# Five small reorderings in a two-layer hybrid decoder step: two load orders, a bank wait, seven slices ahead of the second query tile, and the order of the last steps

## The chip, the core and the metric

The kernel runs on one core of one Trainium2 chip. The metric is the time of one execution on the device in microseconds; the runs of a kernel are given by their median. The profile comes from one execution of its own, whose engines are TensorE (PE, with its weight loads as PEld), VectorE (DVE), ScalarE (ACT), GpSimd (POOL) and SyncE (SP, which here only issues DMAs). All instructions are placed by hand: each engine runs its own list in order, and semaphores tie the lists together.

## What is computed

One inference step of two layers for a prompt of 512 tokens and 8 single-token samples, 520 tokens in all, in fp32. Layer 0 mixes a pooling branch and an mLSTM, layer 1 is a sparse attention with 16 query heads in 4 kv groups. The parts that matter here are the two output projections with their residual adds, the gate projection of layer 1, its window and selected attention, and the final norm:

```python
y = jnp.einsum('bte,ed->btd', jnp.concatenate([y_pool, y_m], axis=-1), w_out)   # layer 0, 2048 x 2048
return x + y
...
proj = jnp.einsum('btd,de->bte', h, w_in)                    # layer 1; its 48 gate columns are the gate tile
gate = jax.nn.sigmoid((gts + b_gate)).reshape(B, T, N_HEADS, 3)
o = gate[..., 0:1] * o_c + gate[..., 1:2] * o_s + gate[..., 2:3] * o_w
y = jnp.einsum('bte,ed->btd', o.reshape(B, T, NSA_W) * jax.nn.silu(z), w_out)   # layer 1
...
y_prompt = rmsnorm(xp, final_g)
```

## The kernel before

**Tiles.** Every projection is cut into tiles of 128 output columns, numbered 0 to 145 through the whole kernel. `w_raw` (WR) and the split weights `w_hi` (WH) and `w_lo` (WL) have two slots, chosen by the tile's parity. An fp32 product is made of three products of halves: hi x hi, hi x lo, lo x hi. ScalarE makes a high part by a copy that rounds, and GpSimd or VectorE the low part by subtraction. `project` (L442) runs a tile over 16 slices of the contraction, for two halves of 260 tokens: six matmuls per slice. `w_split` counts the tiles whose weights are split, `proj_done` the tiles that TensorE has finished, and `proj_read[parity]` the tiles of a parity whose PSUM banks have been emptied.

**Output projections.** `out_pe`, `out_dve`, `out_act` and `out_sp` are the four engines' parts of one of them, r = 0 for layer 0 and r = 1 for layer 1. Tiles 0 to 3 are plain (`project`). The other twelve form six pairs; a pair is computed with seven products of quarter size (Strassen's scheme; `quick_product`, L670) of 24 matmuls each, from the four weight blocks that `load_pair` fetches, 512 KB each. For a product VectorE forms a sum of blocks where one is needed (`quick_sum`, L606 to L616), ScalarE makes its high part (`quick_hi`, L597), VectorE its low part (`quick_lo`, L624), TensorE waits for that, and VectorE joins results in PSUM (`quick_join`, L642 to L646; the seventh product waits for the third join). In between VectorE empties finished tiles and adds the residual (`empty`, L715), ScalarE squares them (L815), VectorE adds the squares (L720). `t_lo` counts the low parts that VectorE makes in the opening of the stage: the two lead tiles' weights (`lead_lo`, L704) and four token blocks (L698). In layer 0 the lead splits are the first and second of them, in layer 1 the first and fourth (`LO_TURN`). The first pair's blocks overwrite what these splits read, so `load_pair` waits for them. `out_sp` also issues the residual loads: `residual(i)` waits until tiles 2i - 2 and 2i - 1 are emptied, since the two buffers of `x_res` hold two tiles. In layer 0 the call `late()` between residual(0) and residual(1) stores the last mLSTM states (L1041).

**Gate tile.** Tile 73, 48 columns, is computed by `gate_tile` (L459) behind layer 0's output projection, in 32 turns of three matmuls: 14 slices of the first 260 tokens, 14 of the second, then the last two slices of both. VectorE's low parts of the residual stream (`xg_lo`, L536) release the turns one by one. They stand in VectorE's list as 14 for the first half, `empty(7, 0)` (tile 71), 7 for the second half, `empty(7, 1)` (tile 72), 9 more, and two additions of squares. Then follow `norm_pe` (L488), which needs these additions, and the first tile of layer 1. Tile 73 uses banks 2 and 3; tile 71 has banks 6 and 7, tile 69 had banks 2 and 3.

**Attention.** Each of the four kv groups has 14 projection tiles. Its last four, the z tiles, are spread over the 16 query tiles n of the attention: TensorE turns the probabilities of tile n (L1576, waits for the exponentials, `at_exp`), computes the scores of tile n + 1 (L1503), then some slices of a z tile, and then the value products (L1601 to L1609). Meanwhile VectorE takes the maxima of tile n + 1 (L2330 to L2333) and ScalarE its exponentials (L1853). `cuts` says how the 16 slices of a z tile are spread over its four query tiles.

**End.** After the last pair VectorE empties tile 144 (`empty(7, 0)`) and the two halves of tile 145 (`last_half`, L804 and L807). ScalarE squares (L815), weighs by the final gain (L820), and loads the table of the square root (L476). TensorE turns three blocks, sums the squares per token (L1632, L1633), and turns the rest (L1645, L1647); ScalarE and VectorE scale in turn blocks of 512 columns into rows (L1913, L2475), and SyncE writes them out, row tiles 3, samples, 0, 1, 2, in two DMAs of 1024 columns each.

Of the kernel before, what the change touches and what calls it, by code (L numbers as in the profile page):

```python
# [17 lines left out]
ACT = mybir.ActivationFunctionType  # L18
# [3 lines left out]
P = 128  # L22
D = 2048
KT = D // P
TP, NS = 512, 8
# [173 lines left out]
def trunk(nc, I, O):  # L199
    ctx = ExitStack()  # L200
    with ctx:
# [248 lines left out]
        def gate_tile(pe, t):  # L450


            pe.wait_ge(S["w_split"], t.n + 1)
            pe.wait_ge(proj_read[t.p], t.m)
            turns = [(k, c) for c, ks in enumerate((AHEAD, G1_ORDER[:14])) for k in ks] + [(k, c) for k in (14, 15) for c in (0, 1)]
            for at, (k, c) in enumerate(turns):
                pe.wait_ge(S["h_ready"], 2 * KT + (at + 1 if at < 28 else 29 + (at - 28) // 2))
                for x, (w, h) in enumerate(((WH, HH), (WH, HL), (WL, HH))):
                    mm = nc.tensor.matmul(PS[0:48, 2 * t.p + c, 0:HALF], lhsT=w[:, t.w, k, 0:48],  # L459
                                          rhs=h[:, k, c * HALF:(c + 1) * HALF],  # L460
                                          start=(at in (0, 14) and x == 0), stop=(k == KT - 1 and x == 2))
            mm.then_inc(S["proj_done"], 1)
# [244 lines left out]
        def out_dve(dve, own, r, base, late=None):  # L707
# [50 lines left out]
            for i in range(N_QUICK):  # L758
# [18 lines left out]
                if i < N_QUICK - 1:  # L777
# [5 lines left out]
                    quick_lo(dve, own, after, 2)  # L783
            empty(7, 0)
            if r == 0:
                for x, k in enumerate(G1_ORDER[:14]):
                    xg_lo(dve, own, 14 + x, k, hi_half)
                    if x == 6:
                        empty(7, 1)
                for x, k in enumerate(G1_ORDER[14:]):  # L790
                    xg_lo(dve, own, 28 + x, k)
                add_squares(7, 0)
                add_squares(7, 1)
            else:
                last_half(dve, own, 1)
                add_squares(7, 0)

        def last_half(dve, own, c):

            half, last = slice(c * HALF, (c + 1) * HALF), Pair(1, N_QUICK - 1)  # L800
            if c == 0:
# [3 lines left out]
                                    ).then_inc(proj_read[1], 1)  # L805
            dve.wait_ge(proj_read[1], N_TILES // 2 + 1 - c)
            nc.vector.tensor_scalar(XR[:, 0, half], XY[:, KT - 1, half], PR[:, R_GF + KT - 1:R_GF + KT], None, ALU.mult  # L807
                                    ).then_inc(S["fin_x"], 1); own.done("fin_x")

        def out_act(act, own, r, base):  # L810
# [56 lines left out]
            if r == 0:  # L867
# [11 lines left out]
                xg_hi(act, own, 15)  # L879
            else:  # L880
                square(7, 0)
                weigh(7, 0)
                table(own, ACT.Sqrt)

# [20 lines left out]
        def out_sp(sp, r, base, nxt, late=None):  # L905
# [10 lines left out]
            if late is not None:  # L916
                late()
            residual(1)
            load_pair(sp, Pair(r, 0))
            for i in range(N_QUICK):  # L920
# [41 lines left out]
        def _(sp):  # L962
# [204 lines left out]

            for x, i in enumerate(ROWS):
                for a in range(2):
                    sp.wait_ge(S["fin_act"], 2 * x + a + 1)  # L1170
# [4 lines left out]
                    elif a:  # L1175
                        sp.dma_start(O["y_sample"][:, 0], YSROW[0:NS]).then_inc(S["y_out"], 16)
            for name, n in (("y_out", 16 * (2 * NT + 1)), ("row_out", 16 * 20), ("row_smp", 16 * 24), ("row_first", 64), ("win_out", 16 * 33), ("c_out", 64 * NS),
                            ("st_out", 192), ("v_saved", 80), ("m_out", 64),
# [5 lines left out]
        def _(pe):  # L1184
# [195 lines left out]
            for g in range(4):  # L1380
# [186 lines left out]
                for n in range(16):  # L1567
# [12 lines left out]

                    cuts = (4, 9, 12, 14, 16) if jj == 0 else (0, 4, 9, 14, 16)
                    if n == 0:
                        project(pe, Tile(A_BASE, 10, g, 14), part=(4, 8), bank=2)
                        cmp_turn()
                        project(pe, Tile(A_BASE, 10, g, 14), part=(8, 9), bank=2)
                    else:
# [924 lines left out]
```

## Time and profile before

| what | value |
|---|---|
| median of three runs | 2144.17 us (2143.68 to 2144.45) |
| profiled execution, its own time | 2143.44 us |
| its span, first to last instruction | 2140.6 us |
| TensorE busy | 2104.0 us, 98% of the span |
| VectorE, ScalarE, GpSimd busy | 52%, 36%, 29% |
| mean granted clock of TensorE | 0.996 |
| DMA, mean over the span | 131 GB/s |

The span leaves 2.8 us of the execution's time outside, at its start and end. Busy time of TensorE is modelled with overlap and says little by itself. More is said by the waits in its timeline, which a number in brackets shows behind a row: how long the engine stood idle before that row's first instruction, and what ended it.

### The profile page before, as it was taken

Reading aid. Unit: us, or ns where it says so; the run is one execution under the profiler, and the core shown is the slowest. Engines: PE = TensorE matmul, PEld = TensorE weight load, DVE = VectorE, ACT = ScalarE, POOL = GpSimd, SP = SyncE. Lnnn points to the kernel's source line nnn. Section 1 sums busy time; section 2 is a strip of 40 time slices with the busy share of each in tenths; the row PEclk is TensorE's granted clock in tenths of the full one; section 3 lists DMA queues with packets and bytes.
Section 4 is the critical chain, followed back from the end, with each engine's and each line's share of the span. In section 5 each row is a group of like instructions: output and inputs, shape, how many; then the busy total and the mean of one; then the engine's idle time right before and its main releaser. Section 6 shows DMA issues by size and latency. Waiting matters only on the chain.

```text
span 2140.6 us, 43258 instructions
## 1 busy us (share of the span) xinstructions
PE 2104.0 (98%) x17683; PEld 2000.5 (93%) x17683; DVE 1107.9 (52%) x2036; ACT 771.8 (36%) x1091; POOL 618.8 (29%) x472
## 2 busy tenths in 40 slices
PE   8999999999999999999999999999999999999998
PEld 7999999989999899999998998999998998999998
DVE  6423325135252378885246532664336642568886
ACT  5312124233232353463234322442234422346554
POOL 2444543424434230004330243114331242212000
PEclk9999999999999999999999999999999999999999
DMA  7333555537456334546554345353544246351444
GB/s 260 93 93 95 166 156 127 182 107 202 132 118 199 109 107 128 145 138 198 147 135 109 101 114 144 99 144 82 152 117 135 80 116 167 87 136 51 127 126 135
DMA packets 455626, 281.43 MB, mean 131 GB/s; under 512 B 19608, under 2 KB 446168, under 8 KB 454131
## 3 DMA queue, kind: packets, MB, share of 16 engines
q1 hardware_dynamic: 455435, 278.73, 46.4%
q8 instruction: 139, 2.28, 0.5%
q14 instruction: 52, 0.43, 0.1%
HBM read 249.87 MB, written 45.99 MB: 138 GB/s over the span
## 4 chain that ended last, share of the span: by engine, by line
PE 91%; DVE 6%; ACT 1%; issue 1%; DMA 1%; SPq 0%; DVEq 0%; ACTq 0%
PE ps L442 60%; PE ps L670 11%; PE ps L1503 3%; PE ps L1601 2%; PE ps L1576 2%; PE ps L1605 2%; PE ps L1402 1%; PE ps L1537 1%; DVE h_lo L536 1%; PE ps L1328 1%; PE ps L1427 1%; PE ps L1272 1%; DVE h_lo L552 1%; PE ps L1255 1%; PE ps L1337 1%
## 5 line engine op out<-in xcount | busy, mean ns | idle before, releaser
L414 POOL TENSOR_TENSOR w_lo<-w_raw,w_hi 128x512 fp32r<-128x512 f32 (+1 forms) x468 | 618.6, 1353 | 1340.3 <-ACT w_hi L398 999.2
L442 PE MATMUL ps<-h_hi,w_hi 128*128 128x260 f32 x3840 | 802.6, 290 | 5.5 <-DVE h_lo L552 5.4
L442 PE MATMUL ps<-h_hi,w_lo 128*128 128x260 f32 x3840 | 773.7, 283 | 0.0
L442 PE MATMUL ps<-h_lo,w_hi 128*128 128x260 f32 x3840 | 772.4, 283 | 0.0
L442 PEld LDWEIGHTS ps<-h_hi,w_hi 128*128 128x128 f32 x3840 | 596.4, 189 | 29.3 <-issue 17.0
L442 PEld LDWEIGHTS ps<-h_hi,w_lo 128*128 128x128 f32 x3840 | 592.0, 188 | 0.0
L442 PEld LDWEIGHTS ps<-h_lo,w_hi 128*128 128x128 f32 x3840 | 591.3, 188 | 0.0
L398 ACT ACTIVATE w_hi<-w_raw 128x2048 fp32r<-128x2048 f32 x108 | 205.9, 1907 | 534.2 <-PE ps L442 515.1
L520 DVE TENSOR_TENSOR scratch<-ps,rstd 128x520 f32<-128x520 f32 x48 | 33.6, 700 | 266.0 <-PE ps L442 265.4
L1853 ACT ACTIVATE scratch<-ps,scratch 128x128 f32<-128x128 f32 (+3 forms) x128 | 66.4, 524 | 127.1 <-DVE scratch L2333 126.7
L670 PE MATMUL ps<-h_hi,w_hi 128*128 128x260 f32 x384 | 108.4, 282 | 0.4 <-DVE w_lo L624 0.4
L670 PE MATMUL ps<-h_lo,w_hi 128*128 128x260 f32 x384 | 108.4, 282 | 0.0
L670 PE MATMUL ps<-h_hi,w_lo 128*128 128x260 f32 x384 | 108.3, 282 | 0.0
L1840 ACT ACTIVATE rstd<-ps 64x520 f32<-64x520 f32 x24 | 14.5, 603 | 207.2 <-PE ps L442 207.2
L1503 PE MATMUL ps<-scratch 128*128 128x128 f32 (+3 forms) x256 | 80.0, 435 | 0.0
L670 PE MATMUL ps<-quick_ab,w_hi 128*128 128x260 f32 x384 | 71.6, 288 | 3.6 <-DVE w_lo L624 3.6
L670 PEld LDWEIGHTS ps<-h_hi,w_hi 128*128 128x128 f32 x384 | 72.3, 188 | 0.6 <-DVE w_lo L624 0.6
L670 PEld LDWEIGHTS ps<-h_lo,w_hi 128*128 128x128 f32 x384 | 72.3, 188 | 0.0
L670 PEld LDWEIGHTS ps<-h_hi,w_lo 128*128 128x128 f32 x384 | 72.2, 188 | 0.0
L2300 DVE TENSOR_TENSOR scratch<-ps,scratch 128x520 f32<-128x520 f32 x16 | 11.2, 700 | 113.8 <-ACT rstd L1841 113.8
L2218 DVE COPY scratch<-ps 128x512 f32<-128x512 f32 x32 | 22.1, 692 | 80.8 <-PE ps L1402 75.4
L670 PEld LDWEIGHTS ps<-quick_ab,w_hi 128*128 128x128 f32 x384 | 60.2, 192 | 3.8 <-DVE w_lo L624 3.8
(412 smaller groups left out, 2663.8 us busy)
## 6 DMA issues: line engine op xcount, KB each, us to landing
w_raw<-in_w_in SPq DMA_DIRECT2D x113, 1024.0 KB, 5.6
w_raw<-in_w_out SPq DMA_DIRECT2D x48, 512.0 KB, 5.3
scratch<-in_cache_kv_sel SPq DMA_DIRECT2D x256, 64.0 KB, 1.9
scratch<-in_cache_kv_win SPq DMA_DIRECT2D x128, 128.0 KB, 2.5
scratch<-in_cache_kv_cmp SPq DMA_DIRECT2D x256, 64.0 KB, 1.9
out_kvw_s<-in_cache_kv_win SPq DMA_DIRECT2D x24, 512.0 KB
x_scratch<-xy SPq DMA_DIRECT2D x2, 4160.0 KB, 14.3
x_res<-x_scratch SPq DMA_DIRECT2D x32, 260.0 KB, 2.8
```

What stands on the lines that cost most here:

```text
L398: nc.scalar.activation(WH[:, t.w, :, n], WR[:, t.p, :, n], ACT.Copy).then_inc(S["w_hi"], 1); own.done("w_hi")
L414: ins = nc.gpsimd.tensor_tensor(WL[:, t.w, k:k + 4, 0:n], WR[:, t.p, k:k + 4, 0:n], WH[:, t.w, k:k + 4, 0:n].bitcast(F32), ALU.subtract)
L442: mm = nc.tensor.matmul(PS[0:m, bank + c, 0:HALF], lhsT=w[:, t.w, k, 0:m], rhs=h[:, k, c * HALF:(c + 1) * HALF], start=(at == 0 and x == 0 ...
L520: ins = nc.vector.tensor_tensor(halves(out), ps2(t), halves(RS[:]), ALU.mult)
L536: nc.vector.scalar_tensor_tensor(HL[:, k, part], XY[:, k, part], PR[:, R_G1 + k:R_G1 + k + 1], HH[:, k, part].bitcast(F32), ALU.mult, ALU. ...
L670: mm = nc.tensor.matmul(PS[:, bank, 0:HALF], lhsT=w[:, a, kk], rhs=h[:, y], start=(x in (0, 1, 3) and y == 0 and z == 0), stop=(y == 7 and ...
L1503: mm = M(PS[:, r, 0:(i + 1) * P], lhsT=qt[:, jj, i * P:(i + 1) * P], rhs=kT[:, r, 0:(i + 1) * P], start=True, stop=True)
L1576: mm = T(PS[:, 4 + r, s * P:(s + 1) * P], pr[:, 2 * (n % 2) + r, s * P:(s + 1) * P], ident)
L1601: M(PS[:, to, 0:P], lhsT=pt[:, 0, s * P:(s + 1) * P], rhs=vr[:, 0, s * P:(s + 1) * P], start=(s == 0), stop=(s == i))
L1605: M(PS[:, to, P:2 * P], lhsT=pt[:, 1, s * P:(s + 1) * P], rhs=vr[:, 1, s * P:(s + 1) * P], start=False, stop=(s == i), skip_group_check=True)
L1853: ins = A(pr[:, 2 * (n % 2) + r, 0:L], PS[:, r, 0:L], ACT.Exp, bias=S1["st"][:, 4 + n % 2, r:r + 1], scale=SCALE, accum_out=S1["st"][:, n ...
L2218: CP(pt[:, 1], PS[:, 7, :]).then_inc(S["d_kb"], 1); own.done("d_kb")
```

## The change

It has six parts. In `out_sp` the first pair's four blocks are issued before residual(1) instead of behind it, in both layers. `gate_tile` waits for one emptied tile of its parity less (tile 69 instead of tile 71). In the attention's first z tile of each group the slices go 7, 3, 1, 1 to the first four query tiles instead of 5, 3, 2, 2 (four slices lie ahead of the loop in both). At the end, ScalarE loads the table of the root before it squares tile 144 rather than behind the weighing; VectorE takes the sum of tile 145's second half ahead of `empty(7, 0)`; and the last row tile leaves in four DMAs of 512 columns, each of which waits for the one engine that made its columns.

```diff
             pe.wait_ge(S["w_split"], t.n + 1)
-            pe.wait_ge(proj_read[t.p], t.m)
+            pe.wait_ge(proj_read[t.p], t.m - 1)
...
-            empty(7, 0)
+            if r == 1:
+                last_half(dve, own, 1, lambda: empty(7, 0))
+            else:
+                empty(7, 0)
...
             else:
-                last_half(dve, own, 1)
                 add_squares(7, 0)
...
-        def last_half(dve, own, c):
+        def last_half(dve, own, c, between=None):
...
             dve.wait_ge(proj_read[1], N_TILES // 2 + 1 - c)
+            if between is not None:
+                between()
...
             else:
+                table(own, ACT.Sqrt)
                 square(7, 0)
                 weigh(7, 0)
-                table(own, ACT.Sqrt)
...
             residual(0)
             if late is not None:
                 late()
+            load_pair(sp, Pair(r, 0))
             residual(1)
-            load_pair(sp, Pair(r, 0))
...
             for x, i in enumerate(ROWS):
+                if x == NT:
+                    for kk in range(4):
+                        sp.wait_ge(S["fin_dve" if kk % 2 else "fin_act"], 2 * x + kk // 2 + 1)
+                        c = slice(kk * 512, (kk + 1) * 512)
+                        sp.dma_start(O["y_prompt"][0, i * P:(i + 1) * P, c], YROW[:, i, c]).then_inc(S["y_out"], 16)
+                    continue
...
-                    cuts = (4, 9, 12, 14, 16) if jj == 0 else (0, 4, 9, 14, 16)
+                    cuts = (4, 11, 14, 15, 16) if jj == 0 else (0, 4, 9, 14, 16)
                     if n == 0:
                         project(pe, Tile(A_BASE, 10, g, 14), part=(4, 8), bank=2)
                         cmp_turn()
-                        project(pe, Tile(A_BASE, 10, g, 14), part=(8, 9), bank=2)
+                        project(pe, Tile(A_BASE, 10, g, 14), part=(8, 11), bank=2)
```

SyncE's list at the opening of layer 0's output projection, before. `x_res` rows are residual loads, `out_c_s` the stores of the states, and the `w_raw` rows of 128x8x128 the blocks of a pair.

```order
L911 DMA x_res<-x_scratch 128x520 [waits proj_read1]
L911 DMA x_res<-x_scratch 128x520 [waits proj_read0]
L1041 DMA out_c_s<-scratch 128x2x256 [waits m_cn] x8
L911 DMA x_res<-x_scratch 128x520 [waits proj_read1]
L911 DMA x_res<-x_scratch 128x520 [waits proj_read0]
L565 DMA w_raw<-in_w_out 128x8x128 [waits t_lo] x4
```

The same place now:

```order
L915 DMA x_res<-x_scratch 128x520 [waits proj_read1]
L915 DMA x_res<-x_scratch 128x520 [waits proj_read0]
L1045 DMA out_c_s<-scratch 128x2x256 [waits m_cn] x8
L565 DMA w_raw<-in_w_out 128x8x128 [waits t_lo] x4
L915 DMA x_res<-x_scratch 128x520 [waits proj_read1]
L915 DMA x_res<-x_scratch 128x520 [waits proj_read0]
```

The four blocks have passed one pair of residual loads. In layer 1 the same rows move in the same way, without the stores between.

TensorE's list in a group's attention, from the third query tile's transposes (L1576) over the fourth's scores (L1503) to the turning back of the second (L1526), before:

```order
L1576 MATMUL ps<-c_common,scratch 128x128 [waits at_exp]
L1576 MATMUL ps<-c_common,scratch 128x128 x5
L1503 MATMUL ps<-scratch 128x512 x2
L442 MATMUL ps<-h_hi,w_hi 128x260 x2
L442 MATMUL ps<-h_lo,w_hi 128x260 x2
L442 MATMUL ps<-h_hi,w_lo 128x260 x2
L442 MATMUL ps<-h_hi,w_hi 128x260 x2
L442 MATMUL ps<-h_lo,w_hi 128x260 x2
L442 MATMUL ps<-h_hi,w_lo 128x260 x2
L1526 MATMUL ps<-c_common,scratch 128x128 [waits at_cb]
```

The same place now, with the lines' new numbers:

```order
L1586 MATMUL ps<-c_common,scratch 128x128 [waits at_exp]
L1586 MATMUL ps<-c_common,scratch 128x128 x5
L1513 MATMUL ps<-scratch 128x512 x2
L442 MATMUL ps<-h_hi,w_hi 128x260 x2
L442 MATMUL ps<-h_lo,w_hi 128x260 x2
L442 MATMUL ps<-h_hi,w_lo 128x260 x2
L1536 MATMUL ps<-c_common,scratch 128x128 [waits at_cb]
```

One slice of two is left here, and likewise one query tile further on; both stand now ahead of the second query tile's transposes, behind the slice that was there.

## Rows read from the trace of the kernel before

**Rows 1.** The page: the span, and the chain that ended last by engine.

```profile
span 2140.6 us, 43258 instructions
...
PE 91%; DVE 6%; ACT 1%; issue 1%; DMA 1%; SPq 0%; DVEq 0%; ACTq 0%
```

**Rows 2.** Timeline of TensorE: start, duration, line, tiles, count, [idle before <-releaser].

```profile
828.76 0.39 PE L670 MATMUL ps<-h_hi,w_hi 128*128 128x260 f32 x1 [0.42 <-DVE w_lo L624]
...
835.48 0.80 PE L670 MATMUL ps<-quick_ab,w_hi 128*128 128x260 f32 x2 [3.58 <-DVE w_lo L624]
...
959.15 0.42 PE L459 MATMUL ps<-h_hi,w_hi 128*48 128x260 f32 x1 [3.88 <-issue]
...
973.58 1.15 PE L488 MATMUL ps<-rstd,c_common 128*128 128x260 f32 x4 [0.20 <-DVE rstd L720]
...
1125.73 0.66 PE L1576 MATMUL ps<-c_common,scratch 128*128 128x128 f32 x4 [1.09 <-ACT scratch L1853]
```

**Rows 3.** Timeline of SyncE's issues in the opening of layer 0's output projection.

```profile
804.59 2.46 SPq L1041 DMA_DIRECT2D out_c_s<-scratch  x3
...
815.17 6.53 SPq L911 DMA_DIRECT2D x_res<-x_scratch  x2
821.75 4.31 SPq L565 DMA_DIRECT2D w_raw<-in_w_out  x4
```

**Rows 4.** Timeline of VectorE in the first pair.

```profile
831.68 1.23 DVE L606 TENSOR_TENSOR w_unsplit<-w_raw 128x1024 f32<-128x1024 f32 x1 [2.97 <-DMA w_raw<-in_w_out]
...
849.78 0.44 DVE L646 TENSOR_TENSOR ps<-ps,scratch 128x260 f32<-128x260 f32 x1
```

**Rows 5.** Landing times of the blocks (L565), then of the residual loads (L911).

```profile
DMA to landing us min/median/max: 3.6/5.3/8.0
...
DMA to landing us min/median/max: 2.5/2.8/9.8
```

**Rows 6.** Timeline of ScalarE ahead of the first product.

```profile
825.24 0.64 ACT L815 ACTIVATE scratch<-xy 128x520 f32<-128x520 f32 x1 [3.19 <-DVE xy L715]
826.32 1.06 ACT L597 ACTIVATE w_hi<-w_raw 128x1024 fp32r<-128x1024 f32 x1 [0.44 <-DMA w_raw<-in_w_out]
```

**Rows 7.** TensorE by stretches: length, busy (matmuls), granted clock, DMA share, GB/s.

```profile
835.40:839.90 4.50, 4.42 (x24) 0.63 0.07 9
...
848.56:851.44 2.88, 2.88 (x26) 1.00 0.46 129
```

**Rows 8.** Stretches: length, busy PE, PEld, DVE, ACT, POOL, clock, DMA.

```profile
780.00:787.00 7.00, 4.27 (x34) 3.85 (x32) 6.83 (x6) 1.96 (x4) 5.63 (x4) 1.00 0.02 6
...
1125.70:1130.90 5.20, 5.17 (x37) 4.64 (x38) 2.99 (x10) 1.62 (x5) 0.00 (x0) 1.00 0.00 0
1130.90:1137.60 6.70, 6.70 (x71) 5.38 (x70) 4.35 (x12) 1.94 (x5) 0.00 (x0) 1.00 0.05 14
```

**Rows 9.** Timelines of VectorE and ScalarE, opening of layer 1's output projection.

```profile
1990.65 0.70 DVE L715 TENSOR_TENSOR xy<-ps,x_res 128x520 f32<-128x520 f32 x1
...
2002.17 1.06 ACT L597 ACTIVATE w_hi<-scratch 128x1024 fp32r<-128x1024 f32 x1 [3.69 <-PE ps L442]
```

**Rows 10.** Timelines of GpSimd and VectorE around the gate tile.

```profile
953.44 3.01 POOL L414 TENSOR_TENSOR w_lo<-w_raw,w_hi 128x192 fp32r<-128x192 f32 x4 [167.81 <-ACT w_hi L398]
...
963.50 8.56 DVE L536 SCALAR_TENSOR_TENSOR h_lo<-xy,params,h_hi 128x260 fp32r<-128x260 f32 x9
972.09 1.44 DVE L720 TENSOR_TENSOR rstd<-rstd,scratch 128x520 f32<-128x520 f32 x2
```

**Rows 11.** Timeline of ScalarE: the end of the fourth query tile's exponentials.

```profile
1137.24 0.20 ACT L1853 ACTIVATION_READ_ACCUMULATOR scratch<-ps,scratch 128x1 f32 x1
```

**Rows 12.** The end: timelines of TensorE and SyncE, and the last stretch.

```profile
2124.51 0.35 PE L1632 MATMUL ps<-c_common,rstd 128*128 128x1 f32 x2 [0.18 <-ACT scratch L890]
...
2135.18 1.10 SPq L1174 DMA_DIRECT2D out_y_prompt<-final_rows  x1
...
2134.00:2141.00 7.00, 0.09 (x1) 0.00 (x0) 0.83 (x2) 0.44 (x1) 0.00 (x0) 0.88 0.79 314
```

More of the change, by code:

```diff
@@ L1176, in _ @@
                         sp.dma_start(O["y_sample"][:, 0], YSROW[0:NS]).then_inc(S["y_out"], 16)
-            for name, n in (("y_out", 16 * (2 * NT + 1)), ("row_out", 16 * 20), ("row_smp", 16 * 24), ("row_first", 64), ("win_out", 16 * 33), ("c_out", 64 * NS),
+            for name, n in (("y_out", 16 * (2 * NT + 3)), ("row_out", 16 * 20), ("row_smp", 16 * 24), ("row_first", 64), ("win_out", 16 * 33), ("c_out", 64 * NS),
                             ("st_out", 192), ("v_saved", 80), ("m_out", 64),
```

## The prediction

> **What bounds the kernel now.** Read the page first: TensorE is on 91% of the chain that ended last [rows 1], so the end moves only by what changes TensorE's waits, its clock, or the few microseconds after its last matmul. The second view is therefore the timeline of TensorE alone, in which every wait stands in brackets. The change touches five of them [rows 2]: 0.42 and 3.58 us ahead of the first two products of the first tile pair in layer 0's output projection, 3.88 us ahead of the gate tile, 0.20 us behind it, and 1.09 us ahead of the second query tile's transposes. The last occurs once in each of the four kv groups, at 1125.73, 1369.93, 1614.13 and 1858.33, so four times. After that come the other engines' timelines around each wait, to see who ends it and who is next.
>
> **Loads of the first pair, layer 0.** SyncE works its list in order. It stores the states (three issues from 804.59, over by 807.05), then waits for VectorE's emptied tiles before it issues the residual loads at 815.17 and about 821.4, and only then the four weight blocks, from 821.75 [rows 3]. These blocks end VectorE's wait of 2.97 us ahead of the addition at 831.68 [rows 4]. In the new order the blocks stand ahead of the residual loads and wait for t_lo alone: VectorE's two lead splits, the second of them over at 809.7, just ahead of the work that VectorE has done by 815. So they are issued between 807 and about 811.5. Even the longest landing of such a block, 8.0 us [rows 5], ends by 819.5. Residual loads wait for events at 815.15 and later, so SyncE is free for them in time: no cost there.
>
> What is late next? ScalarE must square tile (1,0) first, from 825.24 for 0.64 us; its first high part, which takes 1.06 us, then starts at 825.91 instead of 826.32 [rows 6]. VectorE subtracts for 1.23 us (the size of the addition in [rows 4]) and is through at 828.30. So the first product waits no longer: TensorE was free at 828.76 - 0.42 = 828.34. The addition follows at 828.33 instead of 831.68: 3.35 us sooner. VectorE shows no idle time from that addition until 849.78 [rows 4], so that whole chain moves by 3.35 us. The second product starts at 835.48 - 3.35 = 832.13, with a wait of about 0.6 us in place of 3.58.
>
> The clock adds to it. The product that follows the wait has a granted clock of 0.63 and takes 4.45 us, until 839.93, against 2.88 for a product at 1.00 [rows 7]. A wait of 1.09 us leaves the clock at 1.00 in this trace (the stretch behind it has 1.00 [rows 8]), so one of 0.6 should too. That is 1.57 us more: TensorE is 3.35 + 1.57 = 4.92 us ahead when the third product starts. VectorE is only 3.35 ahead and becomes the bound twice. The seventh product needs the join at 849.78, over at 850.22, and TensorE used to get there at 851.44 [rows 4, 7]: a slack of 1.2 us, of which 1.57 is now spent, so 0.4 us of waiting. The second pair's second product loses some 0.1 to 0.2 more in the same way. In the following pairs both engines have work for about 20 us, and VectorE has small idle times to give. **Term: 4.92 - 0.5 = 4.4 us**; bounds 3.35 (VectorE's lead alone) and 4.92 (no such waits).
>
> The Trainium skill (TensorE: Matmul & The Clock Gate, "What's actually happening") says that the array runs at 1.2 GHz after idling and returns to 2.4 GHz after sustained work. By that rule 1.57 us return with the wait, as by the row; without it the term would be 3.35 less the waits.
>
> **Loads of the first pair, layer 1.** Here the same move puts SyncE into a wait: the last two blocks need VectorE's second lead split, over at about 1987.5, and behind SyncE now stand the two residual loads that used to go out at about 1979 and 1985. They go out at about 1988.4, behind 1 MB of weights. VectorE empties tile (1,0) at 1990.65 with one of them [rows 9]. By the landing times of such loads, 2.5 to 9.8 us [rows 5], it starts between 1991 and 1998; about 1993.5 behind two 512 KB blocks, by the 5.3 us of such a block [rows 5]. From that work to the first product's low part it is 4.6 us (square, weigh, high part, subtraction: 0.66 + 0.76 + 1.06 + 1.23 and the handovers), and the first product starts at about 2002.1, when ScalarE's wait for the preceding projection ends [rows 9]. So it is late only if the residual lands after 1997.5. **Term: 0**; bounds 0 and 0.7 us lost. Nothing is gained either, since no TensorE wait stood there.
>
> **Gate tile.** The 3.88 us wait ended when VectorE emptied tile 71. Now only GpSimd's low part counts: 953.44 + 3.01 = 956.45 [rows 10]. TensorE starts 2.7 us sooner, in banks that are long read. But its second half needs VectorE's low parts, the last nine of which take from 963.50 to 972.06, and the norm's matmuls behind it need the squares added by 973.53 [rows 10]. VectorE runs from its last join, 23 us before, to there without waiting for anything. The norm started at 973.58 after a wait of 0.20 [rows 2]; it will start at 973.55 after one of about 0.8. **Term: 0**; bounds: 0.05 gained, 1.5 lost if the clock falls in the stop-and-go (rival B).
>
> **Seven slices.** A slice is six matmuls, a quarter of a 2.88 us product: 0.72 us [rows 7]. Two of them move from ahead of the fourth and fifth transposes to ahead of the second. There the exponentials are ready at 1125.68 and TensorE would come at 1124.64 + 1.44 = 1126.08: the 1.09 us wait goes, with 0.40 to spare. The third transposes are 5.2 us further in both kernels [rows 8]. From them, at 1130.9, to the fourth's exponentials, over at 1137.44, it is 6.54 us, plus 0.05 for the handover; TensorE's own work there was 6.70 and is now 5.98 [rows 8, 11]. So a new wait of 0.6 us stands ahead of the fourth transposes. Before the fifth, work falls from 4.86 to 4.14 us, while the chain behind it was 4.15 long; of that VectorE wins some 0.2, as the combination of the third tile now happens inside the new wait. No wait there. Per group 1.09 - 0.6 = 0.5 us. **Term: 4 x 0.5 = 2.0 us**; bounds 0 (the new wait as long as the old) and 4.36 (no new wait).
>
> **End.** The table of the root loads while ScalarE idles, so the half tile's squares come 1.5 us sooner, and the 0.18 us wait ahead of the token sums goes [rows 12]; the half tile emptied sooner shortens a VectorE stretch that nobody waits for. Behind that TensorE works without a wait. The rows go out at 314 GB/s over the last 7 us, and SyncE's issues have grown to 1.10 us [rows 12]: the queue is full, and four pieces of 256 KB cannot drain sooner than two of 512. **Term: 0.2 us**; bounds 0.4 lost (two more issues, each 0.2 late) and 0.5 gained.
>
> The Trainium skill (DMA: Bandwidth & Descriptors, "Measured (HBM→SBUF, 128 partitions, SWDGE, issued from GpSimd)") wants DMAs of 1 MiB or more for three quarters of the peak, which speaks against the four pieces. The rows of the end show a full queue with 512 KB pieces, so I price it at nothing; taken at its word it would make the last 1 MB a few tenths slower.
>
> **Sum.** 4.4 + 0 + 0 + 2.0 + 0.2 = 6.6 us off the profiled span of 2140.6 [rows 1]: 2134.0, and off that execution's 2143.44: 2136.8. The runs' median is 0.7 above it, 2144.17; so **2137.6 us**, 0.31% less. A measurement of this kernel tells about 0.2% (4.3 us) from no change, the bound at 2139.9.
>
> **Rivals.** *B, the clock falls at the gate tile.* From 964 on TensorE gets work for 0.36 us in each 0.5 to 1.4. Against it: from 780 to 787, with 4.27 us busy of 7.00, the clock stayed at 1.00 [rows 8]. If it falls, the matmuls up to the gates run at half speed for a product's length: up to 1.5 us. Time 2139.1.
> *C, the new wait equals the old one.* If the fourth transposes wait 1.1 us in each group, since the chain of scores, maxima and exponentials has more handovers than I counted, the two slices only move the wait. Time 2137.6 + 2.0 = 2139.6.
> *D, more is gained.* VectorE catches up (0.5) and the new waits are 0.3 us (1.2 in four groups): 2135.9.
> *E, the loads do nothing.* If t_lo is not what I take it for, or the store of the states keeps the blocks back until 821, the first term is at most 1 us: 2141.0. Against it: SyncE has nothing between 807.05 and 815.17 [rows 3].
> *F, slower.* The residual load of layer 1 lands late behind the weights. Each microsecond after 1997.5 costs one, and a wait of 3.58 us or more costs another 1.57 by the clock. To end above 2144.17 it must land at 2002.5 or later, 14 us after its issue, against at most 9.8 [rows 5]: 2145 or more.
>
> **Chances.** Forecast 0.50 (its own range 2136.8 to 2138.6), B 0.12, C 0.15, D 0.13, E 0.07, F 0.03. Leaving out E and F, and the outer edges of C and D, the range is 2135.6 to 2140.0. Faster by over 0.2%: 0.50 + 0.12 + 0.13 and two thirds of C, 0.85; within 0.2%: the rest of C and E, 0.12; slower: F, 0.03.
>
> **What would show it.** In the timeline of TensorE: no bracket ahead of the first product, about 0.6 ahead of the second and a clock of 1.00 behind it; about 0.4 ahead of the seventh. The gate tile starts near 956.5 minus 4.4, but the distance from VectorE's last join to the norm stays. Ahead of the second transposes no bracket, ahead of the fourth about 0.6. At the end no bracket ahead of the token sums, and the same distance from the last transposes to the end. The forecast is wrong if the fourth transposes wait 1 us, if VectorE still waits for weights at the first pair, or if a bracket appears ahead of layer 1's first product.

## The result and the profile after

The changed kernel takes 2135.59 us (median of six runs, 2134.51 to 2135.90) against 2143.93 for the kernel before (six runs, 2143.49 to 2144.45): ratio 0.9961, 95% interval 0.9950 to 0.9971, 8.3 us or 0.39% less. In a second set the same two kernels gave 2135.52 and 2143.79. The forecast was 2137.6 with a range of 2135.6 to 2140.0: the sign was right, the gain was forecast too small (6.6 us for 8.3), and the measured time lies 0.01 us outside the range. What has to be explained is the 2.0 us by which the forecast itself is off, not that edge.

The profiled execution took 2135.9 us with a span of 2133.5, 7.1 below [rows 1]. It was 0.57 us late before it came to the first place that the change touches. Timeline of TensorE, the last wait ahead of layer 0's output projection, in the kernel before:

```profile
787.71 0.80 PE L442 MATMUL ps<-h_hi,w_hi 128*128 128x260 f32 x2 [3.15 <-DVE h_lo L552]
```

And after:

```profile
788.28 0.51 PE L442 MATMUL ps<-h_hi,w_hi 128*128 128x260 f32 x2 [3.14 <-DVE h_lo L552]
```

So 0.57 us must be added to each distance that is read between the two traces: the change brought 7.7 us in this execution. Over all the traces of this document the same wait ends between 787.58 and 788.28, whatever the kernel, so this is scatter of the part before the change. The spans of the change's other executions in that set are 2132.4 to 2133.5. Of two experiments below one execution each was disturbed, several milliseconds long, and is left out. Timeline of TensorE after, layer 0's output projection (start, duration, line, tiles, count, [idle before <-releaser]):

```profile
832.79 0.51 PE L670 MATMUL ps<-quick_ab,w_hi 128*128 128x260 f32 x2 [0.64 <-DVE w_lo L624]
...
847.62 0.36 PE L670 MATMUL ps<-h_hi,w_hi 128*128 128x260 f32 x1 [0.16 <-issue]
...
952.77 0.32 PE L459 MATMUL ps<-h_hi,w_hi 128*48 128x260 f32 x1 [1.25 <-POOL w_lo L414]
...
960.91 0.32 PE L459 MATMUL ps<-h_hi,w_hi 128*48 128x260 f32 x1 [0.47 <-DVE h_lo L536]
...
962.34 0.32 PE L459 MATMUL ps<-h_hi,w_hi 128*48 128x260 f32 x1 [0.87 <-DVE h_lo L536]
...
963.75 0.45 PE L459 MATMUL ps<-h_hi,w_hi 128*48 128x260 f32 x1 [0.87 <-DVE h_lo L536]
...
965.17 0.45 PE L459 MATMUL ps<-h_hi,w_hi 128*48 128x260 f32 x1 [0.53 <-DVE h_lo L536]
...
970.40 1.06 PE L488 MATMUL ps<-rstd,c_common 128*128 128x260 f32 x4
```

Against [rows 2]: the first product has no bracket (that is, TensorE doesn't stand idle ahead of it), the second 0.64 instead of 3.58, the seventh 0.16. The gate tile starts 6.4 us sooner, but now stops four times, each time for one of VectorE's low parts. Its matmuls stretch from 0.32 to 0.45 us between 962.34 and 963.75, and the norm comes without a wait of its own. SyncE's issues, after, which answer to [rows 3]:

```profile
799.95 7.67 SPq L1045 DMA_DIRECT2D out_c_s<-scratch  x8
807.66 4.62 SPq L565 DMA_DIRECT2D w_raw<-in_w_out  x4
815.82 10.34 SPq L915 DMA_DIRECT2D x_res<-x_scratch  x3
```

The blocks go out at 807.66, between the states and the residual loads, 14 us sooner. (The stores of the states are eight issues before as after; [rows 3] shows the last three.) VectorE no longer waits for them (no bracket, against 2.97 in [rows 4]):

```profile
828.99 1.22 DVE L606 TENSOR_TENSOR w_unsplit<-w_raw 128x1024 f32<-128x1024 f32 x1
```

TensorE by stretches after (length, busy, granted clock, DMA share, GB/s), from the first stop behind the gate tile's low parts to the norm; then VectorE's last sums ahead of the norm:

```profile
960.90:963.70 2.80, 1.11 (x6) 0.98 0.89 380
963.70:970.40 6.70, 6.12 (x27) 0.50 1.06 395
```

```profile
968.32 1.43 DVE L720 TENSOR_TENSOR rstd<-rstd,scratch 128x520 f32<-128x520 f32 x2
```

In the first stretch, two stops with 1.11 us of work in 2.80, the clock is still at its upper level, 2.4 GHz (0.98 over the stretch); then it drops to the lower one, 1.2 GHz, and stays there to the norm. VectorE's sums are over at 969.75 and the norm starts at 970.40, 0.65 behind them; before it was 0.05 (973.53 in [rows 10], 973.58 in [rows 2]).

In the attention the second transposes show no wait in any group. Timeline of TensorE after, first the first group (second, then fourth transposes, each with the row ahead of it), then the same in the second group, whose rows recur 243.2 us on in the two others:

```profile
1122.41 0.39 PE L1619 MATMUL ps<-scratch 128*128 128x128 f32 x2
1122.64 0.60 PE L1586 MATMUL ps<-c_common,scratch 128*128 128x128 f32 x4
...
1133.51 0.39 PE L1619 MATMUL ps<-scratch 128*128 128x128 f32 x2
1134.33 0.44 PE L1586 MATMUL ps<-c_common,scratch 128*128 128x128 f32 x2 [0.43 <-ACT scratch L1863]
...
1377.11 0.39 PE L1619 MATMUL ps<-scratch 128*128 128x128 f32 x2
1377.57 0.33 PE L1586 MATMUL ps<-c_common,scratch 128*128 128x128 f32 x1
```

And the second transposes before, with the row ahead of the one in [rows 2]:

```profile
1124.26 0.39 PE L1609 MATMUL ps<-scratch 128*128 128x128 f32 x2
```

Starts tell more here than brackets. A hold is here the time by which a start is later than it would be with nothing to wait for. Where nothing is waited for, transposes start 0.23 us behind the start of that pair (1122.41, 1122.64). Before, they started 1.47 behind it (1124.26, 1125.73): they were held up for 1.24 us, not for the 1.09 of the bracket, because the bracket counts from the modelled end of the matmul ahead, 0.39 behind its start. The new hold ahead of the fourth transposes is 0.82 - 0.23 = 0.59 in the first group (bracket 0.43) and 0.46 - 0.23 = 0.23 in the others (no bracket at all). The Trainium skill (Perfetto Trace Analysis, "Summary: the profiler window per engine type") has TensorE's reported window run from the start of its prefetch to an estimated end. The rows agree: the pair at 1122.41 is shown as 0.39 us long, and the next transposes start 0.23 behind its start.

Why the first group is different stands in the chain of waits after (start, length, what), here and then in the second group:

```profile
1130.35 0.02 DVEq L2337
1130.37 0.41 issue
1130.78 0.51 DVE ps L2340 x2
```

```profile
1373.95 0.02 DVEq L2337
1373.97 0.04 issue
1374.01 0.51 DVE ps L2340 x2
```

VectorE has passed its wait for the fourth query tile's scores and starts the maxima 0.41 us later, with nothing shown that it waits for; in the other groups it is 0.04. In the kernel before the same instruction has the same delay in the first group (its idle time there is 1.10 us, in the second group 0.75).

Stage by stage, in TensorE's starts (the start offset of 0.57 added):

| up to | before | after | gained in the stage | forecast |
|---|---|---|---|---|
| fourth product of the second pair | 862.99 | 859.22 | 4.34 | 4.4 |
| gate matmuls behind the norm | 984.49 | 981.23 | -0.51 | 0 |
| first group | 1274.27 | 1270.38 | 0.63 | 0.5 |
| second group | 1518.47 | 1513.60 | 0.98 | 0.5 |
| third group | 1762.67 | 1756.78 | 1.02 | 0.5 |
| fourth group | 1960.00 | 1953.09 | 1.02 | 0.5 |
| last matmul | 2133.82 | 2126.49 | 0.42 | |
| end of the span | 2140.6 | 2133.5 | -0.2 | 0.2 with the row above |

At layer 1's opening VectorE and ScalarE show, after:

```profile
1987.23 0.70 DVE L715 TENSOR_TENSOR xy<-ps,x_res 128x520 f32<-128x520 f32 x1 [3.53 <-DMA x_res<-x_scratch]
```

```profile
1995.25 1.06 ACT L597 ACTIVATE w_hi<-scratch 128x1024 fp32r<-128x1024 f32 x1 [1.06 <-PE ps L442]
```

VectorE waits 3.53 us for the residual block and starts 0.6 later than the forecast had it (1993.5, less the 6.9 that the stage had moved: 1986.6). ScalarE behind it still waits for TensorE, 1.06 us where it was 3.69 [rows 9], so nothing is lost. At the end TensorE has no bracket ahead of the token sums. SyncE issues the four pieces, and the stretch with the end of VectorE's last block of rows runs at about the rate that it had before, with a full queue (396 GB/s; in the kernel before 407 from 2134.30 to 2137.30):

```profile
2126.53 4.07 SPq L1177 DMA_DIRECT2D out_y_prompt<-final_rows  x4
```

```profile
2127.00:2130.00 3.00, 0.00 (x0) 0.00 (x0) 0.63 (x1) 0.11 (x1) 0.00 (x0) 1.00 1.01 396
```

### The profile page after: what moved, and what is told of

Read it like the earlier page. It is cut to its first block, busy times and chain, and to the rows that moved or that the text cites. A ratio compares the mean times of both kernels' runs of the same rounds, so it can differ in the third digit from the quotient of the medians.

```text
span 2133.5 us, 43258 instructions
## 1 busy us (share of the span) xinstructions
PE 2103.8 (99%) x17683; PEld 1999.6 (94%) x17683; DVE 1107.6 (52%) x2036; ACT 771.5 (36%) x1091; POOL 618.7 (29%) x472
## 4 chain that ended last, share of the span: by engine, by line
PE 92%; DVE 5%; ACT 1%; issue 1%; DMA 0%; SPq 0%; DVEq 0%; ACTq 0%
PE ps L442 61%; PE ps L670 11%; PE ps L1513 3%; PE ps L1611 2%; PE ps L1586 2%; PE ps L1615 2%; PE ps L1412 1%; PE ps L1547 1%; PE ps L1338 1%; PE ps L1437 1%; PE ps L1282 1%; DVE h_lo L536 1%; DVE h_lo L552 1%; PE ps L1265 1%; PE ps L1347 1%
## 5 line engine op out<-in xcount | busy, mean ns | idle before, releaser
L597 ACT ACTIVATE w_hi<-w_unsplit 128x1024 fp32r<-128x1024 f32 x36 | 38.0, 1061 | 66.2 <-DVE w_unsplit L606 59.2
```

The lines of the kernel that those rows point to most:

```text
L597: nc.scalar.activation(WH[:, a, k], of, ACT.Copy).then_inc(S["q_hi"], 1)
```

## Experiments

Each kernel ran beside the kernel before on the same chip. A difference of medians here is uncertain by about 0.1%, 2 us, by the intervals given, so half microseconds are read from the traces.

### The slices alone

```diff
-cuts = (4, 9, 12, 14, 16) if jj == 0 else (0, 4, 9, 14, 16)
+cuts = (4, 11, 14, 15, 16) if jj == 0 else (0, 4, 9, 14, 16)
...
-project(pe, Tile(A_BASE, 10, g, 14), part=(8, 9), bank=2)
+project(pe, Tile(A_BASE, 10, g, 14), part=(8, 11), bank=2)
```

> The kernel before with the slices 7, 3, 1, 1 and nothing else of the change. Theory 1 (the chain is shorter in three groups): the fourth transposes wait 0.59 us in the first kv group, where VectorE starts its maxima 0.48 us behind the scores, and 0.23 us in the other three, where it starts 0.11 behind; the gain is 0.63 + 3 x 1.0 = 3.6 us, so 2140.3 against 2143.93. Theory 2 (the forecast's step holds, and the rest of the gain seen in the full change comes from elsewhere, as from the other parts): 0.6 us of wait in all four groups, 2.0 us gained, 2141.9.

Measured: 2140.13 us (11 runs, 2139.51 to 2141.69) against 2143.95 (27 runs); ratio 0.9982 (0.9973 to 0.9991): 3.8 us. Its timeline of TensorE has the same single bracket in the attention:

```profile
1138.14 1.09 PE L1576 MATMUL ps<-c_common,scratch 128*128 128x128 f32 x8 [0.43 <-ACT scratch L1853]
```

From the first group's projections (1030.60 in this trace, 1030.03 before) to the end of the attention (1956.89, 1960.00) it is 3.68 us shorter. Theory 1 holds: the gain that was missing from the forecast belongs to the slices, whatever stands in the rest of the kernel.

### The split that the forecast's arithmetic would have chosen

```diff
-cuts = (4, 9, 12, 14, 16) if jj == 0 else (0, 4, 9, 14, 16)
+cuts = (4, 10, 13, 15, 16) if jj == 0 else (0, 4, 9, 14, 16)
...
-project(pe, Tile(A_BASE, 10, g, 14), part=(8, 9), bank=2)
+project(pe, Tile(A_BASE, 10, g, 14), part=(8, 10), bank=2)
```

> The kernel before with the slices 6, 3, 2, 1 ahead of the loop's turns instead of 5, 3, 2, 2 (the change has 7, 3, 1, 1). By the forecast's arithmetic this split is the better one: a wait of 0.37 us stays ahead of the second transposes, none ahead of the fourth, 0.72 us gained in each group, 2.9 in all, 2141.0, against 2.0 for 7, 3, 1, 1. By theory 1, from the distances in the trace of the changed kernel (second to third transposes 5.18, third to fourth 6.72 with two slices, fourth to fifth 4.20 with one): 0.66 us in each group, 2.6 in all, 2141.3, and so 1.0 us slower than 7, 3, 1, 1.

Measured: 2141.55 us (11 runs, 2140.66 to 2143.54), ratio 0.9989 (0.9980 to 0.9998): 2.4 us gained, 1.4 less than 7, 3, 1, 1. Its waits in the first and the second group:

```profile
1125.97 0.66 PE L1576 MATMUL ps<-c_common,scratch 128*128 128x128 f32 x4 [0.38 <-ACT scratch L1853]
...
1369.60 0.66 PE L1576 MATMUL ps<-c_common,scratch 128*128 128x128 f32 x4 [0.36 <-ACT scratch L1853]
```

The bracket is 0.36, the hold 0.16 more, and the attention with its projections is 2.3 us shorter (1030.27 to 1957.90, by the same two places as above). The forecast's arithmetic ranks the two splits the wrong way round; starts taken from the traces rank them rightly.

### The loads of layer 0 alone

```diff
+            if r == 0:
+                load_pair(sp, Pair(r, 0))
             residual(1)
-            load_pair(sp, Pair(r, 0))
+            if r == 1:
+                load_pair(sp, Pair(r, 0))
```

> The kernel before with the first pair's four blocks ahead of residual(1) in layer 0 only. Theory: 4.3 us, as the pairs from the second on stand 4.33 us sooner in the changed kernel (3.76 by the clock of the traces, plus 0.57 by which that execution started late); nothing of it is lost at the gate tile, where the long wait stays and VectorE sets the norm: 2139.6. Rival: the loads bring 3.8 and the 0.6 lost behind it is theirs: 2140.1.

Measured: 2139.5 us (10 runs, 2138.24 to 2140.22) against 2143.95; ratio 0.9978 (0.9969 to 0.9988): 4.5 us. TensorE's rows: the second product's wait, the gate tile, the norm:

```profile
832.61 0.51 PE L670 MATMUL ps<-quick_ab,w_hi 128*128 128x260 f32 x2 [0.64 <-DVE w_lo L624]
...
955.22 0.29 PE L459 MATMUL ps<-h_hi,w_hi 128*48 128x260 f32 x1 [3.87 <-issue]
...
969.67 1.15 PE L488 MATMUL ps<-rstd,c_common 128*128 128x260 f32 x4 [0.56 <-DVE rstd L720]
```

From the last product's last matmul (951.07) to the norm it is 18.60 us, in the kernel before 18.58 (955.00 to 973.58), in the changed kernel 19.17 (951.23 to 970.40). So nothing is lost at the gate tile, and the time has the whole 4.3.

### The gate tile's wait, taken back and alone

Taken back, on the changed kernel (alone, the same line the other way round on the kernel before):

```diff
-            pe.wait_ge(proj_read[t.p], t.m - 1)
+            pe.wait_ge(proj_read[t.p], t.m)
```

> The changed kernel with the old wait of the gate tile (tile 71 emptied). Theory: the granted clock fell to 0.50 behind the four short waits among the low parts, the norm started 0.65 us behind VectorE's last sum instead of 0.05, and the old wait, which comes earlier and in one piece, gives these 0.6 us back: 2135.0 against 2135.6. Rival: the gate tile's early start costs nothing and the 0.6 belongs to something else around it (the earlier loads): 2135.6, and the norm again 0.65 behind VectorE's sum.

Measured: 2135.63 us (five runs), with no trace to read, so it was run again beside the changed kernel itself. The 2135.81 of two expectations below is the median with the disturbed execution counted in.

> The changed kernel once more, unaltered, beside the three others of this set, since the next differences are half a microsecond: 2135.6.

> The changed kernel with the old wait of the gate tile, once more and beside the changed kernel itself, since the first set gave 2135.81 from five runs and no usable profile. Theory: from the end of the last product to the norm 18.3 us, as in the kernel before and with the loads alone, against 18.88 in the changed kernel; 0.5 us faster than the changed kernel of this set. Rival: the same distance and the same time as the changed kernel.

> The kernel before with the gate tile's new wait alone. Theory: TensorE starts the gate tile 2.7 us sooner, stops four times for VectorE's low parts, the granted clock falls to 0.50 there, and the norm starts 0.5 us later than before: 2144.4 against 2143.95. Rival: the clock falls only because the earlier loads shifted the stretch, and alone the new wait costs nothing: 2143.9, norm 18.3 us behind the last product.

Measured: the change 2135.52 (five runs, 2134.45 to 2136.37), without its gate wait 2135.78 (five runs, 2135.48 to 2136.51), the gate wait alone 2144.22 (11 runs) against 2143.79 (15 runs), ratio 1.0001 (0.9992 to 1.0010). The norm with the old wait, and then the clock of the changed kernel once more:

```profile
970.17 1.14 PE L488 MATMUL ps<-rstd,c_common 128*128 128x260 f32 x4 [0.56 <-DVE rstd L720]
```

```profile
963.60:970.24 6.64, 6.05 (x28) 0.51 1.06 398
```

From the last product to the norm it is 18.60 us with the old wait (951.57 to 970.17), 19.08 and 19.17 in the two traces of the change, and 18.71 with the new wait alone. There the clock fell later (the stretch from the third stop to the norm has 0.73), so less of the queue ran at the lower level. In the three traces with the new wait it thus loses 0.1 to 0.6 us by the clock, depending on when it falls, and gains in none. In the runs' times this doesn't show: the changed kernel without it was 0.04 us slower once (2135.63 against 2135.59, in two sets) and 0.26 the other time, within what the runs scatter. The mechanism is shown, its price in the median isn't.

### VectorE's list made longer

```diff
+        VCELL = sb("dve_cell", [1, 1])
...
+                        if g == 0 and r == 1:
+                            for _ in range(24):
+                                step(V.memset(VCELL[:], 0.0))
                         dve.wait_ge(S["ws_or_swap"], 4 + 6 * g + (r + 1))
```

> The changed kernel with 24 clears of a single cell added to VectorE's list in the projections of the first kv group, where VectorE idles for some 6 us. Nothing else differs. Theory: the 0.37 us by which VectorE starts the fourth query tile's maxima late in the first group alone belongs to a place in VectorE's own instruction list (the same place in both kernels, with nothing else shown that it waits for); with 24 instructions more it falls on another one, and the fourth transposes of the first group wait 0.23 us as in the other groups: 0.36 us less there, 2135.2. Rival: it belongs to the first group's work (a semaphore or an operand that comes late), stays at the same instruction, and the wait stays 0.59: 2135.6.

Measured: 2136.35 us (five runs, 2135.30 to 2136.57), with a span of 2133.2 in the profiled one, against 2133.4 for the change. VectorE's maxima and the fourth transposes of the first group:

```profile
1130.08 0.50 DVE L2344 TENSOR_TENSOR ps<-ps,scratch 128x128 f32<-128x128 f32 x2 [0.73 <-PE ps L1514]
```

```profile
1133.63 1.09 PE L1587 MATMUL ps<-c_common,scratch 128*128 128x128 f32 x8
```

The idle time is 0.73 instead of 1.11 and the bracket is gone; third to fourth transposes take 6.20 us (from 1127.43), as in the other groups. So the delay belongs to a place in VectorE's list and not to the work.

The same two kernels, compared instruction by instruction, show that the delay recurs. VectorE in the third group, first in the changed kernel, then with the longer list:

```profile
1614.82 0.35 DVE L2359 TENSOR_SCALAR scratch<-ps,scratch 128x128 f32<-128x128 f32 x1 [0.82 <-PE ps L1619]
...
1666.69 0.50 DVE L2340 TENSOR_TENSOR ps<-ps,scratch 128x128 f32<-128x128 f32 x2 [1.09 <-PE ps L1513]
```

```profile
1614.81 0.35 DVE L2363 TENSOR_SCALAR scratch<-ps,scratch 128x128 f32<-128x128 f32 x1 [1.20 <-PE ps L1620]
...
1665.93 0.50 DVE L2344 TENSOR_TENSOR ps<-ps,scratch 128x128 f32<-128x128 f32 x2 [0.72 <-PE ps L1514]
```

One place has lost 0.37 us, the other has got 0.38. From the first group's attention on, VectorE starts so much late, with no wait that explains it, at five places of the changed kernel (1130.78, 1397.28, 1564.40, 1666.69, 1934.15) and at three with the longer list (1614.81, 1880.98, and 1349.21 with 0.22 us). Counted in VectorE's own list, with its waits, all eight lie whole multiples of 128 instructions apart, and at the other multiples between them 0.2 us or less is seen. So it is a matter of every 128th instruction, and the first group differs from the others because there it meets the maxima that TensorE waits for.

The total didn't follow (the median came out 0.8 us higher, the spans' median 0.2 lower). Of the 0.38 us gained there 0.26 was lost again before the second group's attention (the distance between the traces goes from 0.54 to 0.28), and most of it is the same delay in its new place. The chain of waits with the longer list has 0.23 us ahead of a copy of VectorE there, where the changed kernel has 0.01, and TensorE waits for what follows that copy:

```profile
1348.98 0.23 issue
1349.21 0.14 DVE scratch L2243
```

That it is the refill of VectorE's instructions fits: packets of 8 KB from an instruction queue recur at the same counts of VectorE's list in both kernels, and one starts at 1131.44, 0.7 us behind the first delayed maxima. It isn't proven, since the packets name no engine. The Trainium skill (Runtime: NRT & Kernel Launch, "Instruction fetch mechanics") describes a refill in blocks of 256 instructions, whose crossing it calls mostly hidden. The traces here have 128 for VectorE, and up to 0.38 us in the open.

### The loads of layer 1 alone

The first experiment on the loads with the two layers exchanged.

> The kernel before with the blocks ahead of residual(1) in layer 1 only. Theory: no time, 2143.9. VectorE waits 3.5 us for the residual block ahead of the fourth emptied tile, and TensorE's first product still shows no wait, since ScalarE's high part for it is released by the end of the preceding projection. Rival F of the prediction: the residual block lands late enough for TensorE to wait, and the time is 2144.5 or more.

Measured: 2143.47 us (10 runs) against 2143.50 (21 runs). VectorE waits 3.44 us for the residual block, TensorE nowhere:

```profile
1994.09 0.70 DVE L715 TENSOR_TENSOR xy<-ps,x_res 128x520 f32<-128x520 f32 x1 [3.44 <-DMA x_res<-x_scratch]
```

The part is worth nothing either way, as forecast.

### The end, in two halves

The root's table and the half tile alone, on the kernel before (the four pieces of the last rows left out):

```diff
-            empty(7, 0)
+            if r == 1:
+                last_half(dve, own, 1, lambda: empty(7, 0))
+            else:
+                empty(7, 0)
...
-                last_half(dve, own, 1)
...
+                table(own, ACT.Sqrt)
                 square(7, 0)
                 weigh(7, 0)
-                table(own, ACT.Sqrt)
```

> The kernel before with the earlier table of the root and the half tile emptied sooner, the four output pieces left out. Theory: TensorE's wait of 0.18 us ahead of the token sums goes, TensorE ends 0.4 us sooner, and the span follows by 0.3 to 0.4: 2143.5. Rival: the output queue sets the end and takes the gain, 2143.9.

Measured: 2142.92 us (10 runs) against 2143.50; ratio 0.9998 (0.9989 to 1.0007). In the traces TensorE's last matmul starts 173.39 us behind the wait at the end of the attention (1960.10 to 2133.49), before 173.82: 0.43 gained, and the span (2140.3) follows. Again the hold was more than its bracket of 0.18. The other half, the pieces taken out of the changed kernel:

```diff
-                if x == NT:
-                    for kk in range(4):
...
-                    continue
...
-            for name, n in (("y_out", 16 * (2 * NT + 3)),
+            for name, n in (("y_out", 16 * (2 * NT + 1)),
```

> The changed kernel with the last row tile in two pieces of 1024 columns again. Theory: in the changed kernel the span ended 5.88 us behind VectorE's last block of rows, against 5.65 before, so the four pieces cost 0.2 us: 2135.4. Rival: the four pieces cost nothing or help, the distance stays 5.9 or grows, 2135.6 to 2136.

Measured: 2135.43 us (five runs, 2134.37 to 2136.70). From the start of TensorE's last matmul to the end of the span it is 6.8 us (2126.75 to 2133.5), as in the kernel before (2133.82 to 2140.6), and 7.0 in both traces of the changed kernel. The four pieces cost about 0.2 us: the queue is full in both, and with more pieces in it the end comes later.

### What gains, without what loses

The changed kernel with the old gate wait and two pieces at the end, by the two diffs above.

> The changed kernel with the old wait of the gate tile and with the last row tile in two pieces: the two parts of the change that the traces show as losses of 0.45 and 0.23 us are taken back, the three that gain are kept. Theory: 0.7 us under the changed kernel, 2134.9. Rival: the gate tile's early start evens itself out from one execution to the next, as the two runs with its old wait suggest (2135.81 and 2135.78 against 2135.59 and 2135.52), and only the pieces count: 2135.4 to 2135.6.

Measured: 2135.06 us (five runs, 2134.18 to 2136.18) against 2144.03 in its set; ratio 0.9959 (0.9945 to 0.9973), span 2132.3. It is 0.5 us under the changed kernel, the best median seen, on the side that the traces say and within the scatter of the runs. Its trace has both distances where they should be: 18.61 from the last product to the norm, 6.8 from the last matmul to the end.

## Why the prediction was right or wrong

The direction was right, and every wait that the forecast named was there. The step that failed is the size of the slices' term; the gate tile's term and the price of the four pieces, both put at nothing, failed too, each by less than 1 us.

The medians of the single parts add up to the whole: -4.5 (loads, layer 0), 0.0 (layer 1), +0.4 (gate), -3.8 (slices), -0.6 (table and half), and +0.1 to +0.2 for the pieces, -8.3 to -8.4 in all, against -8.3. Each of them is uncertain by more than the difference, so the agreement is in part luck; the traces give 7.7.

- **The bound and the method held.** All of the gain lies in TensorE's waits and in the clock behind one of them.
- **Loads, layer 0: right in size, with two small errors that cancel.** Forecast 4.4, trace 4.34, run alone 4.5. The lead behind the second wait and the clock was 4.73 where the forecast had 4.92, and the waits behind it took 0.4 of it where it had 0.5. No bracket ahead of the first product, 0.64 ahead of the second (forecast 0.6), VectorE's addition 3.26 us sooner with the offset added (828.99 against 831.68; forecast 3.35), and the clock stayed at 1.00 behind the wait: the second and third product together take 5.88 us (832.79 to 838.67) instead of 7.35 (835.48 to 842.83). The seventh product waited for VectorE, with 0.16 in its bracket and 0.31 by its starts (forecast 0.4).
- **Loads, layer 1: right.** Forecast 0 with VectorE held up until about 1993.5; measured 0 with 1994.09 in the run alone.
- **Gate tile: the term was wrong, rival B was right in kind.** Forecast 0 with the clock unchanged, since a stretch with 4.27 us busy of 7.00 had kept it [rows 8]. The stop-and-go had 1.11 busy of 2.80, and the clock fell. That cost 0.5 us in the trace (no run's median shows it), a third of the 1.5 in rival B, since the norm is also held by VectorE: the first part of the loss fell into time in which TensorE would have waited. B's chance of 0.12 was too low, and it was put as an alternative to the forecast where it could occur with any other case.
- **Slices: the step that failed, a term mis-sized at 2.0 where 3.65 was measured in the trace and 3.8 alone.** Two steps of "1.09 - 0.6 = 0.5 us per group" failed. The 1.09 was a bracket, which counts from a modelled end; TensorE was held up for 1.24. And the 0.6 was right for the first group (0.59) but was multiplied by four, though in the three others VectorE's delay (0.41 against 0.04) isn't there and the hold is 0.23. The same row of VectorE in the second group of the kernel before would have told it: 0.75 of idle time ahead of the fourth maxima against 1.10 in the first. So 1.24 - 0.59 = 0.65 once and 1.24 - 0.23 = 1.01 three times, 3.7 in all. The bounds (0 to 4.36) held it. The forecast also gave the following transposes the full 0.72 us, where 0.63 to 0.66 came.
- **End: the right number, by two misses that cancel.** 0.2 was forecast. TensorE gained 0.42, as its hold was more than the bracket of 0.18, and the four pieces, priced at nothing, gave 0.2 back.
- **Rival D came nearest**, with its lower new waits and 2135.9, at 0.13. The range was cut at its edge of 2135.6. Its number is in part luck: the new waits of 0.3 us stand for holds of 0.59 once and 0.23 three times, but VectorE didn't catch up as it supposes. C, E and F are excluded by the traces above.

By the corrected terms the sum is 4.3 + 0 - 0.5 + 3.7 + 0.2 = 7.7: 2136.5 against 2135.6 measured. For the rest, 0.9, no trace shows a step of the change. It lies within the scatter of executions: against their sets' medians of 2143.93 and 2135.59 the traced execution of the kernel before is 0.5 us fast (2143.44) and that of the change 0.3 slow (2135.9), and the prediction started from 2144.17. That fits, and isn't proof.

## What to carry to other kernels

Where a row recurs, read it in each of its places before you multiply. Engines that run an unrolled list can meet a delay at fixed places of it, so one pass of a loop may have what the others lack. Measure a hold of TensorE from start to start, against a place where nothing is waited for, and not by the bracket. A wait that is split into several short ones behind another engine's small results can be worse than one long wait ahead of them, since the clock can then fall near the end of the queue, where no time is left to make it up. With the one long wait it was low at the queue's beginning and back at the upper level well before the norm (matmuls of 0.42 us from 959.15, of 0.28 from 965.17 on, in the kernel before).

## What the runs showed of the hardware that was not expected

- The bracket understates a hold of TensorE by 0.15 to 0.16 us here (1.09 for 1.24, 0.43 for 0.59), and a hold of 0.23 shows none.
- VectorE starts an instruction 0.35 to 0.38 us late at fixed places of its list, with nothing shown that it waits for. The eight places seen are whole multiples of 128 instructions apart, and with 24 instructions more ahead of them they move to other work.
- Where the granted clock falls in a stretch of stops varies: at 963.7 and 963.6 in the two traces of the change, both behind the second stop, and only behind the fourth (971.40) with the gate's wait alone, where the matmuls at that stop still take 0.32 us. One edit can so cost 0.1 us in one execution and 0.6 in another.
